# Second mixer of a two-block layer: the norms' factor is applied to the projections' results instead of to their input rows

**Trace summary.** One profiled execution on the slowest core, in us unless ns is written; L12 is line 12 of the kernel. 1 busy time (PEld: TensorE's weight loads), 2 busy tenths in 40 slices (PEclk: granted clock), 3 DMA queues, 4 the chain that ended last, 5 costly groups with the idle time before them and its releaser, 6 DMA issues. The chain is left out here.

```text
span 764.7 us, 13034 instructions
## 1 busy us (share of the span) xinstructions
PE 690.5 (90%) x5466; PEld 538.0 (70%) x5466; DVE 357.0 (47%) x570; ACT 295.3 (39%) x432; POOL 46.5 (6%) x84
## 2 busy tenths in 40 slices
PE   3999999899768577668999999999999999999996
PEld 3887778753323132223999989999889999998895
DVE  3568861421110010104956787435776744565443
ACT  4244430241111010005765553767456543354532
POOL 0000000000000000000065660000000000000000
PEclk9999999999998788989999999999999999999999
DMA  8999899999999999999855334412645445554001
GB/s 354 402 416 405 316 425 419 423 410 423 423 422 423 425 421 424 417 414 421 316 218 194 138 112 137 174 35 102 217 166 193 162 169 220 220 218 168 1 1 55
DMA packets 33039, 210.27 MB, mean 275 GB/s; under 512 B 4689, under 2 KB 5073, under 8 KB 8657
## 3 DMA queue, kind: packets, MB, share of 16 engines
q1 hardware_dynamic: 32976, 209.38, 68.8%
HBM read 208.32 MB, written 1.05 MB: 274 GB/s over the span
## 5 line engine op out<-in xcount | busy, mean ns | idle before, releaser
L419 PE MATMUL psum<-XH,whi 128*128 128x256 f32 x736 | 210.6, 286 | 3.7 <-DVE XL L665 2.6
L419 PE MATMUL psum<-XH,wlo 128*128 128x256 f32 x736 | 208.3, 283 | 0.0
L419 PE MATMUL psum<-XL,whi 128*128 128x256 f32 x736 | 207.9, 282 | 0.0
L512 DVE TENSOR_TENSOR wlo<-raw,whi 128x2048 fp32r<-128x2048 f32 (+1 forms) x88 | 169.0, 1957 | 50.7 <-ACT whi L495 50.7
L495 ACT ACTIVATE whi<-raw 128x2048 fp32r<-128x2048 f32 (+1 forms) x79 | 139.5, 1801 | 40.1 <-PE psum L419 22.4
L419 PEld LDWEIGHTS psum<-XH,whi 128*128 128x128 f32 x736 | 139.1, 189 | 7.5 <-DVE XL L665 3.1
L419 PEld LDWEIGHTS psum<-XL,whi 128*128 128x128 f32 x736 | 138.8, 189 | 0.3
L419 PEld LDWEIGHTS psum<-XH,wlo 128*128 128x128 f32 x736 | 138.9, 189 | 0.0
L419 PE MATMUL psum<-raw,G 128*32 128x512 f32 x456 | 69.2, 694 | 18.7 <-DMA raw<-in_w_exp 18.6
L419 PEld LDWEIGHTS psum<-raw,G 128*32 128x32 f32 x456 | 17.9, 124 | 56.5 <-issue 55.8
L1267 ACT ACTIVATE WT<-psum 128x256 f32<-128x256 f32 x8 | 3.1, 384 | 132.8 <-PE psum L419 98.8
(11 more groups left out here) (349 smaller groups left out, 948.8 us busy)
## 6 DMA issues: line engine op xcount, KB each, us to landing
raw<-in_w_exp SPq DMA_DIRECT2D x85, 1024.0 KB, 22.4
raw<-in_w_ff SPq DMA_DIRECT2D x32, 1024.0 KB, 5.0
raw<-in_w_in SPq DMA_DIRECT2D x22, 1024.0 KB, 5.3
raw<-in_w_ada SPq DMA_DIRECT2D x16, 1024.0 KB, 11.8
raw<-in_w_in_t SPq DMA_DIRECT2D x8, 1024.0 KB, 18.2
X<-in_w_exp SPq DMA_DIRECT2D x5, 1024.0 KB, 24.7
raw<-in_w_ada_q SPq DMA_DIRECT2D x4, 1024.0 KB, 17.4
raw<-in_w_out_t SPq DMA_DIRECT2D x4, 1024.0 KB, 9.8
```

The lines of the kernel that those rows point to most:

```text
L419: return e.matmul(o, l, r, start=start, stop=stop, skip_group_check=True)
L512: e.tensor_tensor(wlo[j % NS][:, x], ring[slot[i]][:, x], whi[j % NS][:, x], ALU.subtract).then_inc(*steps_(("lo", j, x.start // 1024), *[ ...
```

**Timings so far.**

| | us |
|---|---|
| median of three runs | 766.76 |
| the profiled execution | 766.49 |
| its span, first to last instruction | 764.7 |
| time around the span | 1.8 |
| start of the first f product on TensorE | 364.2 |
| end of the heads and their output weights | about 554 |
| start of the feed-forward products | about 580 |

**Reference program.**

```python
x = first_block(...)                 # ends in rmsnorm(x, norm_final_g)
xn = rmsnorm_2(x, norm1_g)
u = xn @ w_in                        # 1024 x 5632
q_sb, k_sb, v_sb, f_raw, i_hg, q_hg, g_hg, gate_sb, gate_hg = split(u)
o_sb = stick_breaking_attention(q_sb, k_sb, v_sb)          # 8 heads of 64
f = lb + (1 - lb) * sigmoid(f_raw);  k_hg = (1 - lb) * sigmoid(-f_raw)
o_hg = hgrn2_chunkwise(silu(q_hg), k_hg, i_hg, log(f))     # 4 heads of 128
o_hg = rmsnorm_2(o_hg, hg_norm_g) * silu(g_hg)
merged = sigmoid(gate_sb + bg_a) * (o_sb @ w_o_sb) + sigmoid(gate_hg + bg_b) * (o_hg @ w_o_hg)
h = x + merged @ w_out
h = h + square(relu(rmsnorm_2(h, norm2_g) @ w_ff1)) @ w_ff2
return rmsnorm_2(h, final_g)
```

**Change tried.** The rows are turned unscaled. The turn is a plain transpose of `xn2` (`pe_n3`): of the first half of the columns between the last two expert sums, of the second half inside f. `pe_awake` goes. The squares, `rq` and its two diagonal matrices are made later, behind the halves of the first four pieces, and TensorE multiplies the matrices with a matrix of ones inside q2 (`factor_row`), which lays the factors of all 256 tokens along every partition; VectorE copies that to `RQ`. Projections that are read with features along the partitions (f, q2, g2, sq, sk, all gates) are multiplied by `RQ` on VectorE as they leave PSUM (`dve_scaled`, `dve_gate`). ScalarE no longer reads these: the SiLUs work in place in SBUF, and the gates' bias goes into 16 sigmoids of 128 x 256. Projections with tokens along the partitions (i2, sv) get the factor as the scale of ScalarE's copy. f needs one more pass on VectorE, since the limit of 87 now follows the scaling. Three small loads (`lb`, `bg`, `hng`) move ahead of piece E1 in SP's queue. In the heads' loop the list of pieces is now one for ScalarE (`SB_HIGH`) and one for VectorE (`SB_LOW`), on which the low parts of 156 to 158 come one step later than before (157 and 158 together) and that of 159 after the loop.

```diff
...
+            sp_load(e, E1)
+            sp_small(e, "lb", lbr[:, :, :], a["lb_cols"])
+            sp_small(e, "bg", nbg[:, :], a["b_gate_cols"])
+            sp_small(e, "hng", hng[:, :], a["hg_norm_cols"])
             sp_load(e, E1 + NR)
...
                         if y == NQ:
+                            if n:
+                                pe_n3(e, Banks([1]), 0)
+                                pe_n3(e, Banks([3]), 1)
                             pe_combine(e, y - 1, n)
...
             for t in range(2):
                 act_square(e, t, 0)
+            for q in range(4):
+                if q == 2:
+                    for t in range(2):
+                        act_square(e, t, 1)
+                high_part(e, E1 + q // 2, q % 2)
+                e.wait_ge(*at(("n3", "turned", q)))
+                for c in (2 * q, 2 * q + 1):
+                    e.activation(XH[:, c, :], bank(("n3", q))[:, 256 * (c % 2):256 * (c % 2) + 256], ACT.Copy,
+                                 scale=gcol[:, 2, c:c + 1]).then_inc(*hyb_act(("n3", "H", c)))
+            cur["act"] = E1 + 2
+            act_pieces(e, E1 + 4)
...
+                e.activation(flat(gates[:, 4 * t:4 * t + 4, :]), xn2[:, t, :], ACT.Square, accum_out=sq2[:, t:t + 1]).then_inc(
+                    *hyb_act(("sq2", t)))
...
-            high_part(e, E1, 1)
-            for q in range(4):
...
+            e.wait_ge(*at("s1"))
...
+            act_pieces(e, 140)
             act_silu(e, hgq, "q2")
-            act_pieces(e, 140)
+            act_pieces(e, 142)
...
                 if hd == 0:
-                    act_copy(e, sbq, 0.125, hyb_act, "sq")
...
-                    if hd == 0:
-                        e.wait_ge(*at(("sk", "mm", q)))
-                        e.activation(flat(sbk[:, 2 * q:2 * q + 2, :]), bank(("sk", q))[:, :], ACT.Copy).then_inc(
...
-                    else:
-                        act_gate(e, 4 * (hd - 2), q)
+                    if hd == 1:
+                        act_rows(e, sbv, q, hyb_act, "sv", rq[:, q:q + 1])
...
+                act_pieces(e, SB_HIGH[i])
...
-                if 1 <= i <= 4:
-                    act_gate(e, 8 if i < 3 else 12, (i - 1) % 2)
...
-            e.wait_ge(*hyb_act.last())
-            g = flat(gates[:, o:o + 8, :])
-            e.activation(g, g, ACT.Sigmoid).then_inc(*hyb_act(("sig", o)))
+            e.wait_ge(*loaded("bg"))
+            for n in range(o, o + 8):
+                e.wait_ge(*at(("gate", 4 * (n // 4), n % 4 // 2)))
+                e.activation(gates[:, n, :], gates[:, n, :], ACT.Sigmoid, bias=nbg[:, n:n + 1]).then_inc(*hyb_act(("sig", o)))
...
-        SB_PIECES = [154, 154, 154, 156, 156, 156, 157, 158, 159, 160, 160]
+        SB_HIGH = [154, 154, 154, 156, 156, 156, 157, 159, 159, 160, 160]
+        SB_LOW = [154, 154, 154, 156, 156, 156, 156, 157, 159, 159, 159]
...
+            for t in range(2):
+                dve_xg(e, t, 0)
+            dve_results(e, NQ - 1, (1,))
+            low_part(e, E1, lo_dve, 0)
+            dve_n3(e, 0)
+            for t in range(2):
+                dve_xg(e, t, 1)
+            low_part(e, E1, lo_dve, 1)
+            dve_n3(e, 1)
+            dve_n3(e, 2)
+            low_part(e, E1 + 1, lo_dve, 0)
+            dve_n3(e, 3)
+            low_part(e, E1 + 1, lo_dve, 1)
+            cur["dve"] = E1 + 2
+            dve_pieces(e, E1 + 4)
...
+            e.wait_ge(*hyb_dve.last())
+            e.wait_ge(*at(("sq2", 1)))
...
+            dve_pieces(e, 138)
+            e.wait_ge(*at("rq_row"))
+            e.tensor_copy(RQ, bank("rq_row")[:, 0:256]).then_inc(*hyb_dve(("read", "rq_row")))
+            e.wait_ge(*hyb_dve.last())
             for q in range(2):
-                e.wait_ge(*at(("f", "mm", q)))
-                e.tensor_scalar(tmpA[:, 512 * q:512 * q + 512], bank(("f", q))[:, :], -1.0, 87.0, ALU.mult, ALU.min).then_inc(
-                    *hyb_dve(("read", ("f", q)), ("f_neg", q)))
-            dve_pieces(e, 137)
+                dve_scaled(e, tmpA.rearrange("p (a b) -> p a b", a=4), q, "f", -1.0)
+                e.wait_ge(*hyb_dve.last())
+                e.tensor_scalar(tmpA[:, 512 * q:512 * q + 512], tmpA[:, 512 * q:512 * q + 512], 87.0, None, ALU.min).then_inc(
+                    *hyb_dve(("f_neg", q)))
...
+            dve_pieces(e, 140)
+            for q in range(2):
+                dve_scaled(e, hgq, q, "q2")
             dve_pieces(e, 142)
+            for q in range(2):
+                dve_scaled(e, hgg, q, "g2")
...
+                    for q in range(2):
+                        dve_scaled(e, sbq, q, "sq", 0.125)
...
+                if hd == 0:
+                    dve_scaled(e, sbk, 0, "sk")
+                if hd >= 2:
+                    dve_gate(e, 4 * (hd - 2), 0)
...
+                if hd == 0:
+                    dve_scaled(e, sbk, 1, "sk")
+                if hd == 2:
+                    dve_gate(e, 0, 1)
...
+                if hd == 3:
+                    dve_gate(e, 4, 1)
...
-                dve_pieces(e, SB_PIECES[i])
+                dve_pieces(e, SB_LOW[i])
...
+                if i <= 4:
+                    dve_gate(e, 8 if i < 3 else 12, (i - 1) % 2)
...
+            dve_pieces(e, 160)
...
+        def dve_scaled(e, dst, q, name, by=None):
+
+            d, p = dst[:, 2 * q:2 * q + 2, :], bank((name, q))[:, :].rearrange("p (a b) -> p a b", a=2)
+            e.wait_ge(*at((name, "mm", q)))
+            if by is None:
+                i = e.tensor_tensor(d, p, row2(RQ), ALU.mult)
+            else:
+                i = e.scalar_tensor_tensor(out=d, in0=p, scalar=by, in1=row2(RQ), op0=ALU.mult, op1=ALU.mult)
+            i.then_inc(*hyb_dve(("read", (name, q)), (name, "scaled", q)))
...
-            pe_awake(e, 4, ("gu", NQ - 1))
-            for q in range(4):
...
-                        e.wait_ge(*at(("factor", t)))
-                        i = mm(e, p[:, 256 * (c % 2) + 128 * t:256 * (c % 2) + 128 * t + 128], xn2[:, t, 128 * c:128 * c + 128],
...
-                feature_part(e, banks, w2(q // 2), (2 * q, 2 * q + 1), "f", "n3", hyb_pe)
-            feature_major(e, banks, w2(2), "n3", hyb_pe, "q2")
...
+            fb = Banks([0, 2])
+            feature_part(e, fb, w2(0), (0, 1), "f", "n3", hyb_pe)
+            pe_n3(e, Banks([4]), 2)
+            pe_n3(e, Banks([5]), 3)
+            feature_part(e, fb, w2(0), (2, 3), "f", "n3", hyb_pe)
+            feature_part(e, fb, w2(1), (4, 5), "f", "n3", hyb_pe)
+            feature_part(e, fb, w2(1), (6, 7), "f", "n3", hyb_pe)
+
+            def factor_row():
+                p = Banks([3]).take(e, "rq_row")
+                for t in range(2):
+                    e.wait_ge(*at(("factor", t)))
+                    i = mm(e, p[:, 128 * t:128 * t + 128], C["ones"], hon[:, t, :], t == 0, True)
+                i.then_inc(*hyb_pe("rq_row"))
+
+            feature_major(e, banks, w2(2), "n3", hyb_pe, "q2", factor_row)
...
+        def pe_n3(e, banks, q):
+            p = banks.take(e, ("n3", q))
+            for t in range(2):
+                e.wait_ge(*at(("xg", t, q // 2)))
+                for c in (2 * q, 2 * q + 1):
+                    i = turn(e, p[:, 256 * (c % 2) + 128 * t:256 * (c % 2) + 128 * t + 128], xn2[:, t, 128 * c:128 * c + 128])
+            i.then_inc(*hyb_pe(("n3", "turned", q)))
...
```

More of the change, by code:

```diff
@@ L157, in build @@
         wgt = sb("wgt", [128, 2, 2])
+        lbr = sb("lbr", [128, 2, 4])
+        lb = sb("lb", [128, 4])
+        nbg = sb("nbg", [128, 16])
+        hng = sb("hng", [128, 4])
+        sb("gap1", [128, 88])
         p1 = ExitStack()
@@ L268, in build @@
         NON = ta("non", [128, 128])[:, :]
+        RQ = ta("rqrow", [128, 256])[:, :]
         p3a.close()
@@ L738, in act_copy, with act_rows @@
                     *steps_(("read", (name, q)), (name, "out", q)))
-        def act_rows(e, dst, t, steps_, name):
+        def act_rows(e, dst, t, steps_, name, scale=1.0):
             e.wait_ge(*at((name, "mm", t)))
-            e.activation(dst[:, t, :], bank((name, t))[:, :], ACT.Copy).then_inc(*steps_(("read", (name, t)), (name, "out", t)))
+            e.activation(dst[:, t, :], bank((name, t))[:, :], ACT.Copy, scale=scale).then_inc(*steps_(("read", (name, t)), (name, "out", t)))
         def sp_mixer(e):
@@ L1904, in act_square @@
         def act_square(e, t, n):
-            e.wait_ge(*at(("combined", NQ - 1, n, t)))
+            e.wait_ge(*at(("xg", t, n)))
             e.activation(flat((hgq, hgg)[t][:, 2 * n:2 * n + 2, :]), ps[4 + 2 * t + n][:, :], ACT.Square,
-                         accum_out=(ss, ss2)[n][:, t:t + 1]).then_inc(*hyb_act(("sq", t, n)))
+                         accum_out=(ss, ss2)[n][:, t:t + 1]).then_inc(*hyb_act(("sq", t, n), *[("read", ("acc", t))] if n else []))
         def act_silu(e, dst, name):
             for q in range(2):
-                e.wait_ge(*at((name, "mm", q)))
-                e.activation(flat(dst[:, 2 * q:2 * q + 2, :]), bank((name, q))[:, :], ACT.Silu).then_inc(
```

(23 more changed lines are left out.)

83 lines of the change are left out of this document (19 added, 64 removed).

**Outcome.** New time over old: 0.9922, so faster.

The changed kernel takes 760.43 us (median of 5 runs, 760.12 to 762.41) beside 766.83 for the kernel before: ratio 0.9922, 95% interval 0.9911 to 0.9933, so 6.4 us less. The forecast was 4.5 less (762.3), within 759.9 to 765.8. The direction and the place are right, the size is 1.9 short. Where these 1.9 us lie is what the experiments had to show.

The account below looks back on a forecast made before the run. TensorE was taken as the bound, with time to win only in its waits and needless work. Terms 5.9 - 0.9 - 0.5 + 0.3 - 0.3 + 0 = 4.5 us won, giving 762.3 us; range 759.9 to 765.8.

Parts of the forecast that it names:

- E1: A loaded piece, not a run; its landing bounds f's start, forecast at 355.1 us, with f at 358.3.
- f's start: TensorE's first matmul of f no longer waits for the norms' factor: at 358.3 instead of 364.2, 5.9 us won.
- The small loads: Three small loads ahead of piece E1 make it land later: 0.5 us lost, bounds nothing and 2 us.
- rival (c): The loads bound f: the small loads cost the upper 2 us, 763.8 us; chance 0.05.
- f to the first head: TensorE's stretch from f's first matmul to the first head: 1.4 us more, with eight plain transposes between f's parts at 0.9.
- the factor's row: Two fp32 products of 128 x 128 on TensorE inside q2: 0.5 us lost.
- The wait of 0.3 at i2: TensorE reaches i2 before the low part of 138 ends: 0.3 us lost, bounds nothing and 3 us.
- rival (a): The factor comes late: TensorE waits at i2, the first head or the second; 765.0 us at the upper bound; chance 0.15.
- The heads' lists: In the heads, three TensorE waits of 1.57 us against 1.1 given back: taken as nothing, bounds 1.6 won, 0.7 lost.
- Rival (b): The heads gain too: all three TensorE waits go and nothing is given back, 760.7 us; chance 0.13.
- rival d: TensorE's clock falls ahead of f, as nothing fills its wait: costs 2.0 us, 764.3 us; chance 0.04.
- rival e: VectorE becomes the bound between the heads and TensorE waits at each: at 2.5 us each, 769.8 us; chance 0.07.

Follow-up runs that it names:

- Experiment 3: Changed kernel with the three small loads (`lb`, `bg`, `hng`) issued behind the expert block again: 760.31 us, 0.9911 of the kernel before.
- Experiment 7: Changed kernel with f's scaled reading done twice, 1.4 us more on VectorE: 761.84 us, 0.9935 of the kernel before.
- experiment 4: Changed kernel with the low part of 159 moved from ahead of the first weighing to behind the second merged low part: 759.31 us, 0.9900 of the kernel before.
- experiment 5: Kernel before with only the two lists of pieces, and the low part of 159 ahead of the first weighing: 765.94 us, 0.9989 of the kernel before.
- experiment 2: Changed kernel with one list of pieces again in the heads' loop and no low part behind it: 762.73 us, 0.9946 of the kernel before.
- Experiment 6: Kernel before without the four matmuls on constants ahead of the turn of the rows: 767.65 us, 1.0013 of the kernel before.
- experiments 8 and 11: Changed kernel with 2.8 us more on VectorE at sq's readings: each reading done three times, 760.98 us; four additions in SBUF ahead of them, 760.76 us.

**Why the prediction was right, and where its size was off.**

**f's start: right.** Landing, high part, low part and low rows were forecast at 1.06 + 1.22 + 0.88; they took 3.27 with the hand-overs. The gain counted from the landing was worked out as 5.9 + 0.5 = 6.4 and is 6.36.

**The small loads (0.5 lost): 0.1 to 0.2.** Experiment 3 moves the median by 0.1 us, and the distance from the last expert load to E1 gives the same size. The forecast's 0.5 took the whole loss of rate in a stretch where the small loads landed for their price. That E1 was taken at 357.02 in the first profile looked like rival (c); nine profiles show a landing that varies by 2 us, the expert load ahead of the small loads was late already, and the profile with the small loads behind the experts lies among the later.

**f to the first head (1.4 lost): 0.8 to 0.9.** The turns took 0.79 of the 0.87, the factor's row 0.44 of the 0.5 (378.36 to 378.72, and 0.08 in the step behind it), and the wait in q2 went, as forecast. The wait of 0.3 at i2 did not come. Its chain was worked out to 0.3 us: 394.6 against TensorE's 394.3 there, and 395.7 against 396.1 here, with f 2 us later. Experiment 7 shows that this was no comfort: rival (a) is right about the place, and 0.3 us more on the chain would have made it true.

**The heads' lists (nothing): the term that was mis-sized.** The two halves that should cancel were named rightly, three waits that go, and VectorE's free 1.19 that is lost. The second half was sized well: 2.28 less 1.19 = 1.1, and experiment 4, which undoes it, wins 0.9 to 1.2. The first half was put at the 1.57 of the brackets, and by the distances between starts it is 2.0 (experiment 5). And 1.57 less 1.1 would have left 0.5 won; the forecast took nothing. Experiment 5 has 0.9 to 1.1 us for this part alone. Rival (b), at 760.7, is near the measured time, but by luck: its waits went, something was given back nevertheless, and the cheap small loads and the missing wait at i2 made up for that. What the forecast did not see is that the lists prevent more in the new order. It named the sixteen sigmoids ahead of ScalarE's exponentials and gave them no price; without the lists they bring a wait of 1.58 us, the clock falls behind it, and 2.3 us of the gain would have gone again (experiment 2).

The sum: 0.4 us from the loads, 0.6 from f to the first head and 1.0 from the lists make 2.0, against the 1.9 by which the forecast was short.

**The clock (rival d): a real mechanism that did not apply.** Experiment 6 shows it where the pause is 3.46 us, and the new order's pause of at most 0.78 ahead of f leaves the clock at 1.00. The forecast's reason was the length of the pause, and the rows bear it out: the longest pause followed by 1.00 in these profiles from 300 us on is 1.21 us (at 342.24 in experiment 2). But it had less room than it seemed: a pause of 1.58 in the same run was followed by 0.50, and the forecast's 1.3 lies between the two. That the constants "only fill a wait" was wrong for the old order, by about 0.8 us. It did not enter the sum, since the new order takes the wait away with them.

**VectorE between the heads (rival e): did not come.** VectorE worked 15.21 of 15.74 us in that step and TensorE did not wait. Even 2.8 us more there cost nothing or 0.2 to 0.3 (experiments 8 and 11), since the products get shorter when they come later.

**What to carry to other kernels.**

Count a start from the transfer that bounds it, and look at several profiles before a late start is put down to the change: here the distance from the landing repeated to 0.01 us, while the landing moved by 2. Where one engine's list holds short work that others wait for (masks) and long work that nobody needs yet (low parts), let the long work trail its producer by a step, or the two engines wait for each other in a ring. A busy share near 1 on a helper engine says little: lengthen its work in one place, and see whether the bounding engine waits. A wait of the bounding engine can cost more than its length: look at the granted clock behind it, as in experiment 2.

**What the runs showed of the hardware that was not expected.**

A pause of 3.46 us on TensorE was followed by a granted clock of 0.50 at 362 to 364 us, and by 32 products that took 5.05 us instead of 3.56. A pause of 1.58 us, with TensorE at 1.00 ahead of it, was followed by 0.50 at 534 to 536 us, and by products 0.21 us apart instead of 0.12 (experiment 2).

GpSimd's subtraction of 128 x 128 took 0.40 to 0.47 us beside VectorE's readings out of PSUM, 0.85 beside VectorE's additions with both operands in SBUF, and 2.45 beside a low part, which is such a subtraction four times as long: in both cases about as long as VectorE's instruction itself. The Trainium skill (SBUF — State Buffer, "Who interferes with whom") says that a VectorE instruction with two SBUF inputs contends with a GpSimd instruction that reads SBUF, and that one with at most one SBUF input, outside the two-port modes, does not; these rows agree.

The same load, E1, landed at times up to 2 us apart in nine executions, with the loads running at 414 to 438 GB/s in the stretches of 2 us around it; the expert load ahead of it spread as widely. Three small loads of 2 to 8 KB ahead of it moved its landing by 0.1 to 0.2 us.
